# Both down projections as seven block products of 2x2 blocks

## The chip, the cores and the metric

The program runs on one core of a Trainium2 chip. Its metric is the time of one execution in microseconds (us) of the device, as the median over runs. Engine names in the profile: PE is TensorE's matmuls, PEld its weight loads, DVE VectorE, ACT ScalarE, POOL GpSimd, SP the queue that issues the transfers.

## The reference, cut to what matters

One step of a decoder with two layers: a gated linear recurrence, then an attention layer, each followed by an MLP. The MLP is all that the change touches:

```python
def sq_relu_mlp(x, w_up, w_down):
    h = jax.nn.relu(x @ w_up)
    return (h * h) @ w_down
...
h = h + sq_relu_mlp(rmsnorm(h, p["norm_mlp"][layer]), p["w_up"][layer], p["w_down"][layer])
```

The model width is 1024, the hidden width 4096, and there are 1048 tokens (16 meta, 1024 of the prompt, 8 decoded). So `w_up` is 1024x4096 and `w_down` 4096x1024, in fp32, for each of the two layers.

## The kernel before, in words

Activations lie transposed: a tile holds 128 features on the partitions and the tokens along the free axis, `k.h` has 8 such tiles of 1050 columns (1048 tokens and two of padding). Every fp32 product is made of three matmuls on a high and a low part of each operand (`ORDER`: high by low, low by high, high by high). A high part is a rounded copy, made by ACT or POOL, and a low part is the fp32 value less the high part, made by DVE or POOL.

The class `Mlp` holds both halves of one layer's MLP. Its up projection is already done as seven block products: the tokens are split into two halves of 524 columns (`HALF`), the weights into 2x2 blocks, and for each of 16 pairs of output tiles (`PAIRS`) seven products of 24 matmuls with 262 columns each (`QUARTER`) take the place of eight. DVE forms the weight sums (`sum_weights`, L1966), ACT their high parts (L1647), POOL their low parts (L1614), and the results pass through PSUM, DVE (L1990, L1976) and ACT to a ring of four tiles, from which SP stores them to `kept_a` in DRAM (L1511). While this runs, the residual lies in `kept_h` in DRAM, since the weights of every odd pair use the memory of `k.h`; SP brings it back at the end (`load_h`, L1519).

The down projection is a plain product. Its 32 rows of tiles are taken in 8 groups of four (`GROUPS`). For each group SP loads four tiles of `kept_a` (`load_a`, L1516) and four weight blocks of 128x1024 (`load_down`, L213). ACT and DVE split the activations (L1666, L2080), POOL the weights (L171, L173). TensorE then makes the 8 output tiles one after another, each of 36 matmuls with 350 columns (`products`, L232), and DVE adds each tile from PSUM to the residual (`add`, L2094). Two PSUM slots of three banks take turns.

What lies at the ends: the last product of the up projection (the pair's P3) is followed at once by the first matmul of the down projection. After the down projection of layer 0 comes the block `latents`, which needs the residual normalised: ACT squares each residual tile and makes its high part, DVE sums the squares (L291) and makes the low part (L297). No engine starts on `latents` before all engines have ended the block before. After the down projection of layer 1 comes `finish`, which turns the residual and scales it.

The waits are written out by hand with counting semaphores, and each engine works through its own list in order: an instruction that waits holds up everything behind it on that engine. The seven products have the same names in both projections: P1 takes A11 and B11, P2 A12 and B21, P3 S4 and B22, P4 A22 and T4, P5 S1 and T1, P6 S2 and T2, P7 S3 and T3, where A are blocks of weights, S sums of them, B blocks of activations and T differences of them.

Of the kernel before, what the change touches and what calls it, by code (L numbers as in the profile page):

```python
# [6 lines left out]
F32 = mybir.dt.float32  # L7
F32R = mybir.dt.float32r
# [217 lines left out]
def products(nc, outs, w, x, tiles, nk):  # L226


    for t in tiles:
        for a, b in ORDER:  # L230
            for c, out in enumerate(outs):
                last = nc.tensor.matmul(out, w(a, t), x(b, t, c), start=(t == 0 and (a, b) == ORDER[0]),  # L232
                                        stop=(t == nk - 1 and (a, b) == ORDER[-1]))
    return last
# [1013 lines left out]
def first_product(k, pe, n, g, slot, g_slot, x, x0, nk, width, norm=None):  # L1248


    if k.w_held:
        pe.sem_inc(k.w_used, 1)
    pe.wait_ge(k.w_split, n + 3)
    pe.wait_ge(k.g_free, g - 1)
    for t in range(nk):
        if norm and t == nk - 1:
            norm()
        pe.wait_ge(k.x_ready, x0 + t + 1)
        last = products(k.nc, banks(k, g_slot), w_parts(k, slot, width), x, (t,), nk)
    last.then_inc(k.g_done, 1)  # L1260
    k.w_held = True
# [47 lines left out]
FIRST_X, LATER_X = ("B11", "B21", "T2", "T1"), ("T3", "T4", "B22")  # L1309
# [54 lines left out]
TOTALS = {"up_done": len(PRODUCT), "early_out": len(EARLY_OUT), "taken": len(TAKEN), "quarter": len(QUARTERS),  # L1364
          "squared": len(QUARTERS), "a_stored": 16 * len(QUARTERS) // RINGS, "raw_in": 16 * PAIRS, "summed": len(SUM),
          "w_high": len(WEIGHT), "w_ready": len(WEIGHT), "x_exact": len(EXACT_X), "x_high": len(HIGH_X),
          "x_low": len(LOW_X), "sq_there": len(SQUARE), "sq_summed": len(SQUARE), "norm_done": 2, "rooted": 2,
          "scaled": 2, "h_kept": 16 * (KD - 1), "h_back": 16, "a_in": 16 * GROUPS, "a_hi_there": GROUP * GROUPS,
          "a_ready": GROUP * GROUPS, "cleared": 6}


class Mlp:
# [4 lines left out]
    def __init__(self, k, layer, latent_next=False):  # L1377
# [17 lines left out]
        self.a_in = [sem(f"a_in{j}") for j in range(GROUP)]  # L1395
        self.a_hi_there, self.a_ready, self.cleared = sem("a_hi_there"), sem("a_ready"), sem("a_cleared")
        self.w0, self.g0 = k.n_w, k.n_g
        self.w_next, self.g_last = self.w0 + W_GROUP * GROUPS, self.g0 + (GROUPS - 1) * G_GROUP
        self.sq_next, self.x_next = k.n_sq, k.n_x
        k.n_w += W_GROUP * GROUPS  # L1400
        k.n_g += G_GROUP * GROUPS
# [8 lines left out]
    def place(self, first_at, later_at, tail_at, ua, x_hi, x_lo, g_before):  # L1410
# [103 lines left out]
    def load_a(self, sp, g, j, buffer):  # L1514
        src = self.k.kept_a[bass.ds(g * GROUP + j, 1), :, 0:2 * HALF].rearrange("o p n -> (o p) n")
        sp.dma_start(self.a_raw[buffer][:, j, 0:2 * HALF], src).then_inc(self.a_in[j], 16)  # L1516

# [3 lines left out]
    def load_down(self, sp, n, g, j):  # L1521
        load_block(self.k, sp, n, j % 2, GROUP, 2 * P,
                   rows_of(self.down, GROUP, j * 2 * P, 2 * P, g * (GROUP * P)))

    def sp(self, sp, final):
# [25 lines left out]
        for i in range(2, PAIRS):  # L1551
# [10 lines left out]
            if i == PAIRS - 1:  # L1562
                sp.wait_ge(self.up_done, self.at("up_done", PRODUCT["P2", i]))
                for j in range(GROUP):
                    self.load_a(sp, 0, j, 0)
            self.store(sp, "C11", i)
            if i == PAIRS - 1:
                sp.wait_ge(self.up_done, self.at("up_done", PRODUCT["P3", i - 1]))
                for j in range(2):
                    self.load_down(sp, w0 + j, 0, j)  # L1570
# [3 lines left out]
        for t, x in enumerate(("P6", "P5", "P7")):  # L1574
            sp.wait_ge(self.up_done, self.at("up_done", PRODUCT[x, last]))
            self.load_h(sp, t + 1)
        self.store(sp, "C22", last)
        sp.wait_ge(self.up_done, self.at("up_done", PRODUCT["P4", last]))
# [3 lines left out]
        for t in (5, 6):  # L1582
            self.load_h(sp, t)
        self.store(sp, "C12", last)
        self.load_down(sp, w0 + 2, 0, 2)
# [3 lines left out]
        def step(g, buffer):  # L1589
            for j in range(GROUP):  # L1590
                self.load_a(sp, g + 1, j, buffer)
            self.load_down(sp, self.w_at(g) + 3, g, 3)
            for j in range(3):
                self.load_down(sp, self.w_at(g) + 4 + j, g + 1, j)

        step(0, 1)
        with sp.Fori(0, GROUPS // 2 - 1) as i:
            for half in range(2):
# [2118 lines left out]
```

## Time and profile before

| what | value |
|---|---|
| median of 3 runs | 2910.08 us (2908.8 to 2920.09) |
| span of the profiled execution, first to last instruction | 2905.2 us |
| PE busy / DVE busy / ACT busy / POOL busy | 95% / 50% / 28% / 25% |
| HBM read and written | 204.66 MB and 59.57 MB |
| down projection of layer 0 in the profile | from 1064.40 us |
| down projection of layer 1 in the profile | last add from 2877.52 us |

The profiled execution's time is told as its span; its whole time is not given apart from it. The median less the span is 4.9 us. A share of busy time is a mean over the whole span; matmuls overlap each other, so that PE's busy time shows where it stood still rather than how fast it went.

### The profile page before, as it was taken

To read this page: it belongs to the slowest core of one execution; us is meant where nothing else is said; L and a number is where in the kernel's file an instruction comes from. 1 tells how busy PE (TensorE), PEld (TensorE's weight loads), DVE (VectorE), ACT (ScalarE), POOL (GpSimd) and SP (SyncE) were. 2 spreads that over 40 slices of the span, in tenths; PEclk is the share of its full clock that TensorE was granted. 3 is DMA by queue.
4 is the path that set the end of the run, shared out by engine and by line. 5 is a ranking of instruction groups with operands and counts; after the bars stand their busy time and mean duration, and the time that the engine had idled before them with its cause. 6 is when DMAs were issued, how large, how long until landed. Compare 5 with 4: busy or idle time off the path is not lost. (4 is left out here: it accounts for less than half of the span.)

```text
span 2905.2 us, 54265 instructions
## 1 busy us (share of the span) xinstructions
PE 2771.3 (95%) x22530; PEld 2627.8 (90%) x22530; DVE 1453.9 (50%) x2072; ACT 799.9 (28%) x1350; POOL 734.9 (25%) x533
## 2 busy tenths in 40 slices
PE   6999999989899999999998999899999999999997
PEld 6989889978899999999997988767798999999997
DVE  6566665557643433334546666355466344424243
ACT  3122222223433330110213444333234333210101
POOL 2100000013444433323321010012134443333231
PEclk9999999999999999999999999899999999999998
DMA  4111111122233352232111010466222333532222
GB/s 113 48 59 54 54 54 54 45 84 83 89 107 108 99 203 90 93 104 73 50 40 32 30 31 31 158 249 258 66 96 93 107 100 111 189 103 80 102 73 74
DMA packets 244473, 267.48 MB, mean 92 GB/s; under 512 B 26320, under 2 KB 204288, under 8 KB 242208
## 3 DMA queue, kind: packets, MB, share of 16 engines
q1 hardware_dynamic: 208896, 207.34, 21.9%
q0 software_dynamic: 4608, 41.95, 3.7%
q10 hardware_dynamic: 30752, 14.99, 2.0%
q8 instruction: 175, 2.87, 0.4%
q14 instruction: 42, 0.34, 0.0%
HBM read 204.66 MB, written 59.57 MB: 91 GB/s over the span
## 5 line engine op out<-in xcount | busy, mean ns | idle before, releaser
L2094 DVE TENSOR_TENSOR h<-h,G 128x1050 f32<-128x1050 f32 x120 | 149.7, 1247 | 440.1 <-PE G L232 440.1
L232 PE MATMUL G<-a_hi,w_hi 128*128 128x350 f32 x1536 | 331.1, 323 | 0.0
L232 PE MATMUL G<-a_lo,w_hi 128*128 128x350 f32 x1536 | 331.0, 323 | 0.0
L232 PE MATMUL G<-a_hi,w_lo 128*128 128x350 f32 x1536 | 330.5, 323 | 0.0
L232 PEld LDWEIGHTS G<-a_hi,w_hi 128*128 128x128 f32 x1536 | 262.8, 189 | 0.0
L171 POOL CAST w_hi<-w_raw 128x1024 fp32r<-128x1024 f32 (+2 forms) x84 | 77.2, 919 | 731.4 <-PEq L1245 477.9
L232 PEld LDWEIGHTS G<-a_hi,w_lo 128*128 128x128 f32 x1536 | 262.0, 189 | 0.0
L232 PEld LDWEIGHTS G<-a_lo,w_hi 128*128 128x128 f32 x1536 | 261.3, 189 | 0.0
L1795 PE MATMUL G<-T_lo,wS_hi 128*128 128x262 f32 x768 | 220.4, 287 | 10.1 <-DVE T_lo L1951 10.1
L1795 PE MATMUL G<-T_hi,wS_hi 128*128 128x262 f32 x768 | 219.4, 286 | 0.0
L1795 PE MATMUL G<-T_hi,wS_lo 128*128 128x262 f32 x768 | 219.0, 285 | 0.0
L1666 ACT ACTIVATE a_hi<-a_raw 128x1048 fp32r<-128x1048 f32 x64 | 68.5, 1080 | 510.6 <-DMA a_raw<-kept_a 510.6
L1614 POOL TENSOR_TENSOR wA_lo<-wA_raw,wA_hi 128x512 fp32r<-128x512 f32 x92 | 121.8, 1325 | 339.6 <-DVE wS_raw L1966 295.4
L232 PE MATMUL G<-h_x_lo,w_hi 128*128 128x350 f32 x768 | 178.4, 341 | 13.8 <-DVE h_x_lo L294 10.1
L173 POOL TENSOR_TENSOR w_lo<-w_raw,w_hi 128x1024 fp32r<-128x1024 f32 (+2 forms) x84 | 188.3, 2242 | 6.7
L1614 POOL TENSOR_TENSOR wS_lo<-wS_raw,wS_hi 128x512 fp32r<-128x512 f32 x128 | 167.7, 1332 | 53.6 <-ACT wS_hi L1647 53.6
L232 PE MATMUL G<-h_x_hi,w_lo 128*128 128x350 f32 x768 | 165.6, 324 | 0.0
L232 PE MATMUL G<-h_x_hi,w_hi 128*128 128x350 f32 x768 | 165.3, 323 | 0.0
L1795 PEld LDWEIGHTS G<-T_lo,wS_hi 128*128 128x128 f32 x768 | 146.0, 190 | 11.9 <-DVE T_lo L1951 11.3
L232 PEld LDWEIGHTS G<-h_x_lo,w_hi 128*128 128x128 f32 x768 | 126.4, 190 | 25.9 <-issue 16.5
L1795 PEld LDWEIGHTS G<-T_hi,wS_lo 128*128 128x128 f32 x768 | 146.1, 190 | 0.0
L1795 PEld LDWEIGHTS G<-T_hi,wS_hi 128*128 128x128 f32 x768 | 146.0, 190 | 0.0
(445 smaller groups left out, 6300.0 us busy)
## 6 DMA issues: line engine op xcount, KB each, us to landing
kept_a<-ring SPq DMA_DIRECT2D x128, 262.0 KB, 2.7
a_raw<-kept_a SPq DMA_DIRECT2D x64, 524.0 KB, 5.3
w_raw<-in_w_down SPq DMA_DIRECT2D x64, 512.0 KB, 3.5
wA_raw<-in_w_up SPq DMA_DIRECT2D x96, 256.0 KB, 3.4
wS_raw<-in_w_up SPq DMA_DIRECT2D x32, 256.0 KB, 3.8
kept_h<-h SPq DMA_DIRECT2D x14, 525.0 KB, 6.8
h<-kept_h SPq DMA_DIRECT2D x14, 525.0 KB, 6.7
w_raw<-in_hg_wq SPq DMA_DIRECT2D x8, 512.0 KB, 4.2
```

What stands on the lines that cost most here:

```text
L171: nc.gpsimd.tensor_copy(high, raw).then_inc(k.w_hi_done, 1)
L173: nc.gpsimd.tensor_tensor(low, raw, high, ALU.subtract).then_inc(k.w_split, 1)
L232: last = nc.tensor.matmul(out, w(a, t), x(b, t, c), start=(t == 0 and (a, b) == ORDER[0]), stop=(t == nk - 1 and (a, b) == ORDER[-1]))
L1614: nc.gpsimd.tensor_tensor(self.low_of(x, p)[:, :, :], self.w_raw[p % 2][x][:, :, :], self.w_hi[p % 2][x][:, :, :], ALU.subtract).then_inc( ...
L1666: nc.scalar.activation(self.a_hi[buffer][:, j, at], self.a_raw[buffer][:, j, at], copy).then_inc(self.a_hi_there, 1)
L1795: last = nc.tensor.matmul(self.bank(slot, c), w[u][:, j, :], moving[v][:, j, c * QUARTER:(c + 1) * QUARTER], start=(first and j == 0 and ( ...
L2094: nc.vector.tensor_tensor(h, h, tile(k, (g0 + t) % 2), ALU.add).then_inc(k.g_free, 1)
```

## The change

The down projection of both layers is made of seven block products too. Its 32 rows of tiles are taken in 4 groups of eight (`D_GROUPS`). In a group the rows are paired into blocks 1 and 2, the 8 output tiles into four pairs u = 0 to 3 (`D_UNITS`), the tokens into two halves. For each group and u there are seven products of 24 matmuls with 262 columns: 112 products in a layer, called steps 0 to 27 of each group here. Four PSUM slots, one for each u, are held; after every product DVE adds the slot to one half of one residual tile, and for five of the seven the slot simply goes on accumulating or is begun anew (`GOES_ON`). Weight pieces (128 x 4 x 128) sit in a ring of 12 (`D_SLOTS`); SP refills a slot when its product is done, ACT makes the high part `D_LEAD` = 4 products ahead, POOL the low part. The seven moving operands of a group are loaded again from `kept_a` (eight loads), DVE forms the four differences and the seven low parts by halves, ACT the high parts, at the steps that `down_refills` names. In layer 0 the norm's tiles are taken in the order `NORM_TILES`, four of them before the last product. Some semaphores of `latents` are cleared and given back. The unchanged parts and the deleted functions are left out below.

```diff
+D_GROUPS = D_FF // (2 * KH * P)
+D_UNITS = KD // 2
+D_SLOTS = 12
+D_LEAD = 4
+D_BANKS = ("b", "a0", "a1", "c")
+GOES_ON = {"P6": "P1", "P7": "P6", "P4": "P7", "P3": "P5"}
+RAW_OF = {"A12": ("A12",), "S1": ("A21", "A22"), "S4": ("A11", "A12"), "A11": ("A11",), "S2": (), "S3": ("A21",),
+          "A22": ("A22",)}
+NORM_TILES = (0, 2, 1, 3, 4, 6, 5, 7)
...
+def down_group(g):
+    out = [("P2", g, u) for u in range(D_UNITS)]
+    for products_of in (("P5", "P3"), ("P1", "P6", "P7", "P4")):
+        for a in (0, 2):
+            out += [(e, g, u) for e in products_of for u in (a, a + 1)]
+    return out
...
+    if n + D_LEAD < len(DOWN):
+        e, g, u = DOWN[n + D_LEAD]
+        out += {"P5": [(x, g, u) for x in ("S1", "S4a", "S4")], "P1": [("S3", g, u)], "P6": [("S2", g, u)]}.get(e, [])
...
+        if kind == "dve":
+            steps = (6, 6, 7, 7, 8, 9, 9, 10, 10, 11, 12, 12, 13, 14) if g == 0 else range(14)
+            names = [("exact", *x) for x in twice("T3", "T2")] + [("low", *x) for x in twice("B11")]
+            names += [("exact", *x) for x in twice("T4")] + [("low", *x) for x in twice("T2", "T3", "T4")]
+            out += [(s, (what, x, g, half)) for s, (what, x, half) in at_steps(at, steps, names)]
+            steps = (-1, -1, -1, -1, 0, 1, 2, 3) if g == 0 else (-7, -6, -12, -11, -9, -8, -5, -4)
+            names = [("low", *x) for x in twice("B21")] + [("exact", *x) for x in twice("T1")]
+            names += [("low", *x) for x in twice("T1", "B22")]
...
+FIRST_LOADS = [(x, 0) for x in ("B21", "T1", "T1b", "B22", "B11", "T2", "T3", "T4")]
+LATER_LOADS = [((g - 1) * D_STEPS + s, (x, g)) for g in range(1, D_GROUPS) for s, x in (
+    (12, "B21"), (13, "T1"), (14, "T1b"), (18, "B22"), (21, "B11"), (23, "T2"), (25, "T3"), (27, "T4"))]
...
     def sp(self, sp, final):
...
-                for j in range(GROUP):
-                    self.load_a(sp, 0, j, 0)
+                self.load_operand(sp, "B21", 0)
             self.store(sp, "C11", i)
...
+                for n in range(3):
+                    self.load_piece(sp, n)
+                sp.wait_ge(self.taken, self.at("taken", TAKEN["C11", i]))
+                self.load_piece(sp, 3)
             self.store(sp, "C12", i - 1)
         self.load_h(sp, 0)
+        for n in (4, 5):
+            self.load_piece(sp, n)
+        sp.wait_ge(self.up_done, self.at("up_done", PRODUCT["P6", last]))
+        self.load_h(sp, 1)
+        self.load_piece(sp, 6)
+        sp.wait_ge(self.up_done, self.at("up_done", PRODUCT["P5", last]))
+        for x in ("T1", "T1b"):
+            self.load_operand(sp, x, 0)
+        self.load_h(sp, 2)
+        self.load_piece(sp, 7)
+        sp.wait_ge(self.up_done, self.at("up_done", PRODUCT["P7", last]))
+        self.load_h(sp, 3)
         self.store(sp, "C22", last)
+        self.load_piece(sp, 8)
         sp.wait_ge(self.up_done, self.at("up_done", PRODUCT["P4", last]))
         self.load_h(sp, 4)
         self.store(sp, "C21", last)
         sp.wait_ge(self.up_done, self.at("up_done", PRODUCT["P3", last]))
+        self.load_h(sp, 6)
+        self.load_operand(sp, "B22", 0)
         self.store(sp, "C12", last)
+        self.load_piece(sp, 9)
+        self.load_h(sp, 5)
         for j in range(RINGS):
             sp.wait_ge(self.a_stored[j], self.at("a_stored", 16 * (4 * PAIRS // RINGS)))
+        for n in (10, 11):
+            self.load_piece(sp, n)
+        for x in ("B11", "T2", "T3", "T4"):
+            self.load_operand(sp, x, 0)
+        for n in range(len(DOWN)):
+            more = n + D_SLOTS < len(DOWN) and RAW_OF[down_weight(n + D_SLOTS)]
+            if more or of_step(LATER_LOADS, n):
+                sp.wait_ge(self.up_done, self.product_done(n))
+            if more:
+                self.load_piece(sp, n + D_SLOTS)
+            for x, g in of_step(LATER_LOADS, n):
+                self.load_operand(sp, x, g)
...
     def pe(self, pe):
...
+        def down_product(n):
+            e, g, u = DOWN[n]
+            x, slot = OPERANDS[e][1], n % D_SLOTS
+            pe.wait_ge(self.w_ready, self.at("w_ready", len(WEIGHT) + n + 1))
+            if e in GOES_ON:
+                pe.wait_ge(self.added, self.at("added", DOWN_AT[GOES_ON[e], g, u] + 1))
+            elif n >= D_UNITS:
+                before = {"P2": ("P4", g - 1, u), "P5": ("P2", g, u), "P1": ("P3", g, u)}[e]
+                pe.wait_ge(self.added, self.at("added", DOWN_AT[before] + 1))
+            half_product(x, {"hi": self.d_hi[slot], "lo": self.d_lo[slot]}, D_BANKS[u], e not in GOES_ON,
+                         [D_LOW[x, g, j // 2] if u in (0, 2) and j % 2 == 0 else None for j in range(KH)])
...
     def dve(self, dve):
...
         take("C22", last)
         take("C21", last)
+        for half in range(2):
+            exact_operand("T1", 0, half)
         take("C12", last)
+        normed = 0
+        for n in range(len(DOWN)):
+            add(n)
+            for x, g, u in down_sums(n):
+                sum_pieces(x, g, u)
+            refills(n)
+            if self.latent_next and n in (103, 104, 105, 107):
+                norm_tile(normed)
+                normed += 1
         if self.latent_next:
+            for i in range(normed, KD):
+                norm_tile(i)
```

A `sum_pieces` and a `low_operand` or `exact_operand` are each one DVE instruction with both inputs in SBUF, of 128x512 and 128x1048 elements; an `add` takes 128x524 from PSUM and SBUF.

## Rows read from the trace of the kernel before

**Rows 1.** The page: busy time of each engine, its share and instructions.

```profile
PE 2771.3 (95%) x22530; PEld 2627.8 (90%) x22530; DVE 1453.9 (50%) x2072; ACT 799.9 (28%) x1350; POOL 734.9 (25%) x533
```

**Rows 2.** What PE waited for, 1030 to 1470: total, times, longest.

```profile
PE G L232 <- PEq L563: 6.4, 1, 6.4
PE G L1795 <- ACT E L1655: 0.7, 1, 0.7
```

**Rows 3.** Groups of PE matmuls by line: count, busy, mean ns, idle before.

```profile
L232 PE MATMUL G<-a_hi,w_hi 128*128 128x350 f32 x1536 | 331.1, 323 | 0.0
L1795 PE MATMUL G<-T_lo,wS_hi 128*128 128x262 f32 x768 | 220.4, 287 | 10.1 <-DVE T_lo L1951 10.1
```

**Rows 4.** Timeline of PE and DVE: start, length, line, instruction, idle before.

```profile
1064.40 0.64 PE L232 MATMUL G<-a_lo,w_hi 128*128 128x350 f32 x3
...
1163.32 1.25 DVE L2094 TENSOR_TENSOR h<-h,G 128x1050 f32<-128x1050 f32 x1 [4.57 <-PE G L232]
...
1198.24 1.25 DVE L2094 TENSOR_TENSOR h<-h,G 128x1050 f32<-128x1050 f32 x1 [4.57 <-PE G L232]
...
1436.20 1.25 DVE L1284 TENSOR_TENSOR h<-h,G 128x1050 f32<-128x1050 f32 x1 [2.21 <-PE G L232]
```

**Rows 5.** Timeline of DVE in the up projection: the take of C21, six pairs apart.

```profile
899.91 0.70 DVE L1976 SCALAR_TENSOR_TENSOR ring<-G,rstd 128x524 f32<-128x524 f32 x1 [3.45 <-PE G L1795]
...
1022.77 0.70 DVE L1976 SCALAR_TENSOR_TENSOR ring<-G,rstd 128x524 f32<-128x524 f32 x1 [3.47 <-PE G L1795]
```

**Rows 6.** Timeline of SP's transfers at the switch from up to down.

```profile
1046.06 1.76 SPq L1516 DMA_DIRECT2D a_raw<-kept_a  x4
...
1060.63 0.34 SPq L1511 DMA_DIRECT2D kept_a<-ring  x1
...
1064.59 0.82 SPq L1519 DMA_DIRECT2D h<-kept_h  x2
```

**Rows 7.** Transfers by line, 1048 to 1080: KB each, us to landing.

```profile
h<-kept_h SPq DMA_DIRECT2D x7, 525.0 KB, 7.2
a_raw<-kept_a SPq DMA_DIRECT2D x4, 524.0 KB, 6.2
```

**Rows 8.** Stretches: length, busy of PE, PEld, DVE, ACT, POOL, clock, DMA share, GB/s.

```profile
900.00:920.00 20.00, 20.00 (x167) 20.00 (x166) 8.16 (x11) 7.40 (x13) 8.83 (x7) 1.00 0.33 107
...
1048.00:1052.00 4.00, 4.00 (x35) 4.00 (x34) 1.44 (x4) 0.97 (x3) 0.00 (x0) 1.00 1.02 368
...
1060.00:1064.00 4.00, 4.00 (x35) 4.00 (x34) 0.70 (x1) 1.25 (x2) 3.92 (x3) 1.00 1.03 404
...
1440.00:1460.00 20.00, 17.43 (x91) 16.66 (x92) 5.14 (x7) 1.14 (x1) 8.22 (x7) 0.84 0.42 96
```

**Rows 9.** Instructions by line: duration ns min/median/max, first and last start.

```profile
L1990 DVE TENSOR_TENSOR ring<-G,E x64: 692/703/704, 743.5 to 2506.0; 128x524 f32<-128x524 f32 x64
L1976 DVE SCALAR_TENSOR_TENSOR ring<-ring,rstd x96: 697/1055/2162, 753.3 to 2506.8; 128x524 f32<-128x524 f32 x96
L2080 DVE TENSOR_TENSOR a_lo<-a_raw,a_hi x64: 1234/1243/3452, 1053.6 to 2814.6; 128x1048 fp32r<-128x1048 f32 x64
L1614 POOL TENSOR_TENSOR wS_lo<-wS_raw,wS_hi x128: 1275/1292/1768, 713.7 to 2479.4; 128x512 fp32r<-128x512 f32 x128
```

**Rows 10.** Timeline of DVE and POOL: runs of like instructions are merged.

```profile
904.24 1.89 DVE L1966 TENSOR_TENSOR wS_raw<-wS_raw,wA_raw 128x512 f32<-128x512 f32 x3
906.77 1.35 DVE L1976 SCALAR_TENSOR_TENSOR ring<-ring,rstd 128x524 f32<-128x524 f32 x1
...
906.27 1.29 POOL L1614 TENSOR_TENSOR wA_lo<-wA_raw,wA_hi 128x512 fp32r<-128x512 f32 x1 [10.37 <-DVE wS_raw L1966]
...
1053.56 4.73 DVE L2080 TENSOR_TENSOR a_lo<-a_raw,a_hi 128x1048 fp32r<-128x1048 f32 x4 [2.98 <-ACT a_hi L1666]
```

**Rows 11.** Timeline at the end of layer 0's down projection.

```profile
1440.85 1.25 DVE L297 TENSOR_TENSOR xg_lo_a<-h,xg_hi_a 128x1050 fp32r<-128x1050 f32 x1
...
1442.57 1.21 PE L232 MATMUL G<-xg_lo_a,w_hi 128*128 128x350 f32 x3 [6.41 <-PEq L563]
```

More of the change, by code:

```diff
@@ L223, with products @@
 ORDER = (("hi", "lo"), ("lo", "hi"), ("hi", "hi"))
-def products(nc, outs, w, x, tiles, nk):
+def products(nc, outs, w, x, tiles, nk, begin=0, end=None):
+    end = nk - 1 if end is None else end
     for t in tiles:
@@ L1254, in first_product @@
     pe.wait_ge(k.g_free, g - 1)
-    for t in range(nk):
-        if norm and t == nk - 1:
+    tiles = tiles or tuple(range(nk))
+    for i, t in enumerate(tiles):
+        if norm and i == nk - 1:
             norm()
-        pe.wait_ge(k.x_ready, x0 + t + 1)
-        last = products(k.nc, banks(k, g_slot), w_parts(k, slot, width), x, (t,), nk)
+        pe.wait_ge(k.x_ready, x0 + i + 1)
+        last = products(k.nc, banks(k, g_slot), w_parts(k, slot, width), x, (t,), nk, tiles[0], tiles[-1])
     last.then_inc(k.g_done, 1)
@@ L1308 @@
 SUMS = ("S1", "S3", "S2", "S4")
-FIRST_X, LATER_X = ("B11", "B21", "T2", "T1"), ("T3", "T4", "B22")
+FIRST_X, LATER_X = ("B21", "B11", "T1", "T2"), ("T3", "T4", "B22")
 LAST_WEIGHT_AT = ("A11", "A12", "S2", "S1", "S3", "A22", "S4")
@@ new lines, in twice, with down_refills @@
+def twice(*names):
+    return [(x, half) for x in names for half in range(2)]
+def down_refills(kind):
+    out = []
+    for g in range(D_GROUPS):
+        at = g * D_STEPS
+        if kind == "dve":
[6 more added lines that the diff above has]
+            names += [("low", *x) for x in twice("T1", "B22")]
+            out += [(max(at + s, -1), (what, x, g, half)) for s, (what, x, half) in zip(steps, names)]
+        else:
+            steps = (6, 7, 7, 8, 8, 9, 10, 11) if g == 0 else (2, 3, 4, 5, 6, 7, 9, 10)
+            out += [(s, (x, g, half)) for s, (x, half) in at_steps(at, steps, twice("B11", "T3", "T2", "T4"))]
+            steps = (-1, -1, -1, -1, 1, 2) if g == 0 else (-14, -13, -11, -10, -8, -7)
+            out += [(max(at + s, -1), (x, g, half)) for s, (x, half) in zip(steps, twice("B21", "T1", "B22"))]
+    return sorted(out, key=lambda x: x[0])
@@ new lines @@
+D_HIGH = {x: len(HIGH_X) + n for x, n in counted(*[x for _, x in D_ACT]).items()}
+D_LOADED = [16 * sum(len(RAW_OF[down_weight(m)]) for m in range(n % D_SLOTS, n + 1, D_SLOTS)) for n in range(len(DOWN))]
+D_SLOT_LOADS = [16 * sum(len(RAW_OF[down_weight(m)]) for m in range(j, len(DOWN), D_SLOTS)) for j in range(D_SLOTS)]
+OPERAND_LOADS = {"B21": ("B21", "lo", "B21"), "T1": ("B12", "lo", "T1"), "T1b": ("B11", "hi", "T1"), "B22": ("B22", "lo", "B22"),
+                 "B11": ("B11", "lo", "B11"), "T2": ("B22", "lo", "T2"), "T3": ("B12", "lo", "T3"), "T4": ("B21", "lo", "T4")}
@@ L2116, in dve @@
-        with dve.Fori(0, GROUPS // 2 - 1) as i:
-            for half in range(2):
-                group(i * 2 + 1 + half, 2 - half)
-        if self.latent_next:
-            norm = (self.residual, None, self.square, self.x_hi, self.x_lo, k.rstd[:, :], self.sq_next, self.x_next)
-            for t in range(KD):
-                add_tile(k, dve, g_last + t, (g0 + t) % 2, t)
-                if t:
-                    norm_dve_tile(k, dve, t - 1, *norm)
-            norm_dve_tile(k, dve, KD - 1, *norm)
-        else:
-            for t in range(KD):
-                add(g_last, t)
+        normed = 0
```

346 lines of the change are left out of this document (201 added, 145 removed).

## Prediction

> **What bounds the kernel now.** I read the page first: TensorE is busy for 95% of the span and no other engine for more than half of it [rows 1]. Busy time does not say how fast it goes, so the list of PE's waits comes next: over the whole down projection of layer 0 and both its ends PE waits 0.7 us for ScalarE at the switch, and 6.4 us behind it [rows 2]. The down projection is one unbroken row of matmuls. The groups of matmuls come after them: the down projections use 350 columns, the up projection 262 [rows 3], and both kinds can be timed in this trace. Output tiles of 36 matmuls follow each other at (1198.24 - 1163.32) / 6 = 5.82 us [rows 4], 161.7 ns a matmul. In the up projection six pairs of 168 matmuls take 1022.77 - 899.91 = 122.86 us [rows 5], 2.925 us for a product of 24, 121.9 ns a matmul. VectorE, GpSimd and the transfers all have slack in both [rows 8]. So PE's own pace bounds the stage, and a change that spares it columns is paid for, until something else is late.
>
> **What the change removes.** A layer's down projection lasts from 1064.40 to its last add at 1436.20 [rows 4], 371.8 us. In its place stand 112 products of exactly the up projection's form; at 2.925 us they take 327.6 us. The difference is 44.2 us, 88.4 us for both layers. That the shape goes at this pace is shown by 32 pairs of the same code; I put no bounds on it.
>
> **The switch from up to down.** Its clock here is zero when the last pair's P2 is done and SP starts to load (1046.06); the last P3 ends at 1064.5 [rows 6], so step n should start at 18.4 + 2.925 n. Until now four loads of 524 KB and seven of 525 KB lie here [rows 7]. Now an operand is 4 x 262 = 1048 KB and a weight piece 256 KB, and the weights are read twice. In SP's order B21 comes first, and from it to T3, the operand that DVE needs at step 6, lie six operands (T1, T1b, B22, B11, T2, T3: 6288 KB), five stores of 262, seven residual tiles of 525 and twelve pieces, of which P5's and P3's have two loads each (20 x 256): 16,393 KB. The transfer engines are full at 368 to 404 GB/s at this place before [rows 8], while 512-byte rows in the up projection move 107 GB/s at a third of the engines' time, 324 GB/s if they were full. I take 358 GB/s, 350 KB a us. B21 is through at 3.0, T3 at 3.0 + 16,393 / 350 = 49.8, and, with 2 us for a transfer's start and signal (6.2 to 7.2 us to landing [rows 7] are mostly queue), seen at 51.8. DVE asks for it after step 6, at 38.9. It stands in DVE's list ahead of all later adds, so what is late next is not T3's product but the PSUM slots.
>
> From 51.8 DVE does two differences for T3 and two for T2 (1.18 us each, four such passes in 4.73 us [rows 10]) and adds 7 and 8 (0.70 us [rows 9]): 57.9. That add releases step 10, due at 47.7. Then it goes on without a pause: up to add 12 there are six more operand passes (1.18), four sums (1.89 / 3 = 0.63 [rows 10]) and four adds, 12.4 us, to 70.3, where step 14 is due at 59.4; two passes and add 13 follow at 73.4, and step 15 is due at 62.3. So the first group ends 11 us late by plain durations. From 51.8 on DVE runs 16 instructions with two SBUF inputs beside GpSimd; such an instruction has a median of 1055 ns against a least of 697 in the up projection [rows 9], 0.36 us lost, 5.8 us for 16. The clock I leave out: after PE stood still for 6.4 us the trace shows 0.84 granted as the mean of 20 us [rows 8, 11], a mix of the levels 1.2 and 2.4 GHz, but here DVE sets the pace until PE is warm again. I take 17 us a layer, 34 in all. Bounds: with 390 GB/s and nothing lost, 7 us; with 324 GB/s and GpSimd's eight passes of 1.29 us [rows 9] paid in full, 26 us.
>
> **The later groups.** Transfers: 32 loads of 256 KB and 8 of 1048 KB are 16.6 MB (in KB of 1024) in 28 x 2.925 = 81.9 us, 207 GB/s, against 368 and more at full use [rows 8]; T3 is asked for at step 25 and needed after step 28, and the 5.8 MB issued from step 21 on take 16.5 us of the 20.5. Hidden. ScalarE makes 28 copies of a piece and 14 half operands, as light as now. VectorE has 28 adds (0.70), 20 sums (0.63) and 22 operand passes (1.18): 58.3 us of 81.9. But 14 of the passes and 16 of the sums fall in steps 0 to 13: 9.8 + 10.1 + 16.5 = 36.4 us of 41.0, and the 0.36 us lost beside GpSimd bring it to 41.4. In the two steps with three sums it falls 1.7 us behind; P3 of a u starts one product after its P5, so 2.925 - 0.70 - 0.1 for the handoff = 2.1 us are free. I take 1.5 us a group, for six groups 9 us. Bounds: nothing, if the losses fall where PE is not waiting; 3.7 us if GpSimd's 14 passes shut out every such instruction, since 26.6 + 18.1 = 44.7 us must then go one after another in 41.0.
>
> The row behind this: a scaling of the ring started 0.50 us after a GpSimd pass and took 1.35 us in place of 0.70; that pass ended 0.79 us after it started [rows 10]. By the Trainium skill, "SBUF — State Buffer", section "Who interferes with whom", a VectorE instruction with two SBUF inputs contends with a GpSimd instruction that reads SBUF, and the later one blocks until the first is finished. The row agrees for VectorE, nearly the whole overlap being lost. By the rule alone the six groups would pay 6 x 3.7 = 22 us where I take 9.
>
> **The ends.** In layer 0 PE now stands for 6.41 us before `latents` [rows 11]: one add and two norm tiles of two passes on DVE, then 0.47 us from the end of the last pass (1442.10) to the next matmul. After the change four norm tiles follow the last add: 0.70 + 4 x 2 x 1.18 + 0.47 = 10.6 us, 4.2 more. Bounds: nothing more, if two tiles are done while PE works, and 8.6, if two passes meet GpSimd's gain and split as one a_lo pass of 3452 ns did [rows 9]. In layer 1 the last add is 0.70 in place of 1.25 us: 0.5 less. The cleared semaphores lie on GpSimd between blocks, and their cost I put at nothing: GpSimd stands idle there longer than a few instructions take. The first product's own operand B21 is loaded 18.4 us ahead and takes 5 us to land and some 5 to split (two passes on ScalarE, two on DVE), so the first steps are covered; without that cover it would be 10 us.
>
> **The sum.** -88.4 + 34 + 9 + 4.2 - 0.5 = -41.7 us. It is made against the profiled span of 2905.2 us, which gives 2863.5; the median of the three runs is 4.9 above this span, which I take to stay. So 2868 us.
>
> **The rivals.** *Nothing else is late.* The queue runs at 390 GB/s or over and DVE's losses fall into its slack: -88.4 and the ends, 2825 us. For it speaks the 404 GB/s row; against it the order of loads, with T3 behind 16 MB.
>
> *VectorE beside GpSimd is the bound in every burst.* 26 us at each switch, 3.7 in six groups, 8.6 at the end: -88.4 + 52 + 22 + 8.6 - 0.5 = -6, 2904 us; with a plain 17 us at the switches it is 2886. For it speaks the 0.36 us lost in the median; against it, that adds from PSUM keep their length (692 to 704 ns) [rows 9]. The rule of the Trainium skill named above would make this the likelier case.
>
> *Slower.* VectorE pays all of GpSimd's time in all 28 steps of a group: 58.3 + 28 x 1.29 = 94.4 us a group, 377.6 a layer, 5.8 above today; with the end of layer 0, 2926 us. It decides from 92.9 us a group, that is when 34.7 of GpSimd's 36.1 us are lost. Steps 14 to 27 speak against it, where DVE has 8 passes and 4 sums in 41 us.
>
> That the products do not shorten can't be: their pace stands in the trace.
>
> **How the numbers follow.** The forecast has 0.57, with 2840 to 2895 as its own range from its bounds; nothing late 0.17; VectorE bound in bursts 0.18; slower 0.08. The bound of 0.5% is 14.6 us, about what three runs from 2908.8 to 2920.09 can tell. Faster than 2895.5: the first two and a third of the third, 0.80. Within: the rest of the third, 0.12. Slower 0.08. The range 2834 to 2898 leaves out "nothing late" below, and above the slower case and the upper end of the third, but holds what lies between them and the forecast.
>
> **What would show it.** A product at 2.93 us in the later groups, and a down projection of 327 us plus its stalls. At the switch, DVE idle until an operand has landed, PE waiting for an add of DVE at steps 6 to 16, about 17 us in all. Two-input passes on DVE at over 1.5 us in steps 0 to 13, with PE waits of one to two us. About 10.6 us idle before `latents`. Wrong: no PE wait at the switch (the queue is faster than I take it), or PE waits in every step of a group (VectorE is the bound).

## The result, and the profile after

The changed kernel takes 2893.27 us (2892.43 to 2894.79, four runs) beside 2909.44 for the kernel before: ratio 0.9939, 95% interval 0.9923 to 0.9955. It is faster by 16.2 us where 41.7 were forecast; 2893 lies inside the range, 25 us above the predicted time. The profiled execution has a span of 2891.2 us.

The page and PE's list of waits from 1030 to 1470 us (total, times, longest) answer to [rows 1, 2]:

```profile
PE 2704.9 (94%) x23298; PEld 2554.2 (88%) x23298; DVE 1730.5 (60%) x2428; ACT 969.4 (34%) x1622; POOL 900.5 (31%) x629
```

```profile
PE G L233 <- PEq L564: 10.5, 1, 10.5
PE G L1960 <- issue: 9.5, 6, 3.5
PE G L1960 <- DVE h L2268: 5.6, 3, 1.9
PE M L1960 <- issue: 4.8, 4, 2.5
PE M L1960 <- DVE T_lo L2231: 4.6, 2, 2.6
```

The one row of matmuls is broken now. PE has lost 66 us of busy time [rows 1], and part of it came back as waits, in the down projection and behind it. Where they lie is seen from three timelines.

**The switch.** PE, DVE, ACT and SP in layer 0 (start, length, instruction, idle before and what ended it), and the stretches of ten us with the granted clock, the transfers' share and GB/s in the last columns:

```profile
1047.06 0.37 SPq L1636 DMA_DIRECT2D B_raw<-kept_a  x1
...
1059.76 0.39 PE L1960 MATMUL G<-T_lo,wA_hi 128*128 128x262 f32 x1 [1.02 <-ACT E L1786]
1061.45 0.93 SPq L1636 DMA_DIRECT2D T_raw<-kept_a  x1
...
1072.51 2.41 DVE L2227 TENSOR_TENSOR T_raw<-T_raw,T_second 128x1048 f32<-128x1048 f32 x2 [8.72 <-DMA T_second<-kept_a]
...
1081.38 0.36 PE L1960 MATMUL M<-T_lo,d_hi 128*128 128x262 f32 x1 [2.60 <-DVE T_lo L2231]
1085.18 0.59 PE L1960 MATMUL M<-T_lo,d_hi 128*128 128x262 f32 x1 [2.03 <-DVE T_lo L2231]
...
1085.47 1.08 ACT L1799 ACTIVATE B_hi<-B_raw 128x1048 fp32r<-128x1048 f32 x1 [7.32 <-DMA B_raw<-kept_a]
...
1101.09 2.41 DVE L2227 TENSOR_TENSOR T_raw<-T_raw,T_raw 128x1048 f32<-128x1048 f32 x2 [3.09 <-DMA T_raw<-kept_a]
...
1108.23 0.36 PE L1960 MATMUL G<-B_lo,d_hi 128*128 128x262 f32 x1 [2.52 <-issue]
...
1122.73 0.36 PE L1960 MATMUL M<-T_lo,d_hi 128*128 128x262 f32 x1 [2.53 <-issue]
```

```profile
1076.00:1086.00 10.00, 5.38 (x38) 4.91 (x38) 9.46 (x12) 1.84 (x4) 1.70 (x1) 0.84 1.08 383
1086.00:1096.00 10.00, 9.15 (x52) 8.85 (x52) 9.18 (x10) 3.79 (x7) 7.49 (x4) 0.64 0.95 327
1096.00:1106.00 10.00, 9.71 (x80) 9.50 (x79) 6.88 (x8) 6.26 (x8) 4.94 (x3) 1.00 1.10 357
```

T3 is seen 54.0 us after B21's load was issued (51.8 predicted). But T1, whose arrival the prediction does not time, holds DVE up for 8.72 us first, and B22 holds ACT up for 7.32 us ahead of the next weight piece. So PE waits before T3 is there (the 2.60 and 2.03 us shown, 0.97 and 0.85 beside them) as well as behind it (2.52 and 2.53 us). "issue" is idle time whose end the profile puts down to nothing; here DVE's late adds are the likely cause. The transfers are at or near their full share (0.95 to 1.10) in these thirty us. After PE's waits of 2.60 and 2.03 us the granted clock of the next ten us is 0.64, a mix of the 1.2 and 2.4 GHz levels.

**A later group.** DVE and POOL at the start of the second group of layer 0, and PE's wait:

```profile
1168.49 0.70 DVE L2268 TENSOR_TENSOR h<-h,M 128x524 f32<-128x524 f32 x1 [2.23 <-PE M L1960]
...
1169.90 0.69 DVE L2258 TENSOR_TENSOR d_raw<-d_raw,d_raw 128x512 f32<-128x512 f32 x1
1170.62 0.69 DVE L2258 TENSOR_TENSOR d_raw<-d_raw,d_spare 128x512 f32<-128x512 f32 x1
1171.23 2.33 DVE L2227 TENSOR_TENSOR T_raw<-T_raw,T_raw 128x1048 f32<-128x1048 f32 x1
1173.49 0.69 DVE L2268 TENSOR_TENSOR h<-h,G 128x524 f32<-128x524 f32 x1
...
1170.73 1.73 POOL L1745 TENSOR_TENSOR d_lo<-d_raw,d_hi 128x512 fp32r<-128x512 f32 x1 [9.03 <-DVE d_raw L2258]
...
1188.84 0.36 PE L1960 MATMUL G<-B_lo,d_hi 128*128 128x262 f32 x1 [1.88 <-DVE h L2268]
```

The second of the step's three sums (done at 1170.59) releases a POOL pass. It starts at 1170.73, while DVE's third sum runs, and ends at 1172.46. DVE's operand pass starts at 1171.23 and ends at 1173.56, 1.10 us after POOL's end: nearly all of its own 1.24 us ran only once POOL was through. So a step with three sums and a pass takes 1173.49 - 1168.49 = 5.0 us, and there are four of them (steps 0, 1, 4 and 5) where PE needs a product's 2.925 us. PE then waits for one of the late adds, 1.88 us. The second and third groups come to a mean of 85.7 us in layer 0 and 86.5 in layer 1, in place of 28 x 2.925 = 81.9.

**The last group of layer 0.** DVE's norm passes, POOL's work on the next block's weights, and PE:

```profile
1405.61 2.32 DVE L2279 TENSOR_TENSOR xg_lo_a<-h,xg_hi_a 128x1050 fp32r<-128x1050 f32 x1
...
1410.10 2.94 DVE L2279 TENSOR_TENSOR xg_lo_a<-h,xg_hi_a 128x1050 fp32r<-128x1050 f32 x1
...
1414.97 3.44 DVE L2279 TENSOR_TENSOR xg_lo_a<-h,xg_hi_a 128x1050 fp32r<-128x1050 f32 x1
...
1401.33 7.74 POOL L1745 TENSOR_TENSOR d_lo<-d_raw,d_hi 128x512 fp32r<-128x512 f32 x5 [1.64 <-ACT d_hi L1808]
1409.02 2.91 POOL L201 TENSOR_TENSOR w_raw<-w_raw,g_kv 128x1024 f32<-128x1024 f32 x1
...
1408.64 0.56 PE L1960 MATMUL G<-T_lo,d_hi 128*128 128x262 f32 x1 [3.52 <-issue]
1419.12 0.36 PE L1960 MATMUL G<-T_lo,d_hi 128*128 128x262 f32 x1 [2.03 <-issue]
1441.55 1.21 PE L233 MATMUL G<-xg_lo_a,w_hi 128*128 128x350 f32 x3 [10.51 <-PEq L564]
```

Four norm tiles stand between products 103 and 107, ahead of adds that PE's products need; their passes grow to 3.44 us. The profile names no releaser for the two waits inside the group ("issue"); that they are for these adds is read from the order of DVE's list, and the run with the norm later bears it out. The last group's adds span 91.2 us in place of 27 x 2.925 = 79.0: it loses 12.2 us, against 3.8 for groups two and three of layer 0. If it would lose as much without the norm, 8.4 are the norm's. The gap behind it is 10.51 us (10.6 predicted).

The durations by line (min, median, max in ns; first and last start) answer to [rows 9]; the adds are those of layer 0, the others of both layers:

```profile
L2268 DVE TENSOR_TENSOR h<-h,G x84: 684/690/702, 1081.2 to 1431.1; 128x524 f32<-128x524 f32 x84
L2231 DVE TENSOR_TENSOR B_lo<-B_raw,B_hi x48: 1235/1766/2372, 1054.5 to 2802.8; 128x1048 fp32r<-128x1048 f32 x48
L2227 DVE TENSOR_TENSOR T_raw<-T_raw,T_raw x32: 1236/1736/2350, 1101.1 to 2808.0; 128x1048 f32<-128x1048 f32 x32
L1745 POOL TENSOR_TENSOR d_lo<-d_raw,d_hi x224: 1272/1736/2383, 1056.1 to 2847.0; 128x512 fp32r<-128x512 f32 x112
```

The adds, which take one input from PSUM, keep their 0.69 us; the passes with two SBUF inputs have a median of 1.74 to 1.77 for 1.24, and POOL's own pass grows from a median of 1.29 [rows 9] to 1.74.

**What the change came to.** A first group's loss is counted from the start of the up projection's last P4 to the first add of the second group, less 31 products of 2.925 us (P4, P3, 28 and one): 18.1 us in layer 0, 18.2 in layer 1, 36.3 in all. The six later groups lose 3.8, 3.8, 3.8 (taken for the last group of layer 0), 4.7, 4.5 and 4.1, in all 24.7, the norm another 8.4, the longer gap 4.1. With the prediction's two other terms, -88.4 + 36.3 + 24.7 + 8.4 + 4.1 - 0.5 = -15.4 us, beside -16.2 measured.

### The profile page after: what moved, and what is told of

Read it like the earlier page. It is cut to its first block and busy times, and to the rows that moved or that the text cites. A ratio compares the mean times of both kernels' runs of the same rounds, so it can differ in the third digit from the quotient of the medians.

```text
span 2891.2 us, 56353 instructions
## 1 busy us (share of the span) xinstructions
PE 2704.9 (94%) x23298; PEld 2554.2 (88%) x23298; DVE 1730.5 (60%) x2428; ACT 969.4 (34%) x1622; POOL 900.5 (31%) x629
## 5 line engine op out<-in xcount | busy, mean ns | idle before, releaser
L1745 POOL TENSOR_TENSOR d_lo<-d_raw,d_hi 128x512 fp32r<-128x512 f32 x224 | 401.9, 1813 | 335.7 <-DVE d_raw L2258 198.1
L1808 ACT ACTIVATE d_hi<-d_raw 128x512 fp32r<-128x512 f32 x224 | 131.1, 620 | 298.5 <-DVE d_raw L2258 296.4
L1960 PE MATMUL G<-T_lo,d_hi 128*128 128x262 f32 x768 | 221.1, 288 | 10.0 <-issue 5.5
L1960 PE MATMUL G<-T_hi,d_lo 128*128 128x262 f32 x768 | 220.5, 287 | 0.0
L1960 PE MATMUL G<-T_hi,d_hi 128*128 128x262 f32 x768 | 220.5, 287 | 0.0
L1960 PE MATMUL G<-B_lo,d_hi 128*128 128x262 f32 x576 | 166.9, 290 | 22.2 <-DVE h L2268 11.2
L2268 DVE TENSOR_TENSOR h<-h,G 128x524 f32<-128x524 f32 x168 | 116.4, 693 | 96.1 <-PE G L1960 95.8
L1960 PE MATMUL G<-B_hi,d_hi 128*128 128x262 f32 x576 | 165.8, 288 | 0.0
L1960 PE MATMUL G<-B_hi,d_lo 128*128 128x262 f32 x576 | 165.8, 288 | 0.0
L1960 PEld LDWEIGHTS G<-T_lo,d_hi 128*128 128x128 f32 x768 | 147.6, 192 | 11.2 <-issue 7.5
```

The lines of the kernel that those rows point to most:

```text
L1745: nc.gpsimd.tensor_tensor(self.d_lo[n % D_SLOTS][:, :, :], self.d_raw[n % D_SLOTS][:, :, :], self.d_hi[n % D_SLOTS][:, :, :], ALU.subtract ...
L1808: nc.scalar.activation(self.d_hi[n % D_SLOTS][:, :, :], self.d_raw[n % D_SLOTS][:, :, :], copy).then_inc(self.w_high, 1)
L1960: last = nc.tensor.matmul(self.bank(slot, c), w[u][:, j, :], moving[v][:, j, c * QUARTER:(c + 1) * QUARTER], start=(first and j == 0 and ( ...
L2268: nc.vector.tensor_tensor(side, side, self.both(D_BANKS[u]), ALU.add).then_inc(self.added, 1)
```

## The experiments

The theory: the later groups and the norm are lost to DVE's two-input passes, which take turns with POOL's reads; the first group is lost to operands that come late behind the bytes in the queue. The rivals: POOL itself is late with the low parts; DVE has too much work for the group; the order of DVE's list loses the first group. Each diff is against the changed kernel and cut to the main lines. "First" is the first group's loss in layers 0 and 1, "group" the mean of groups two and three of layer 0 (81.9 without loss), all in us. The kernel before had 2908 to 2910 in every comparison.

| kernel | median | ratio to before, interval | first | group |
|---|---|---|---|---|
| changed kernel | 2893.27 | 0.9939 [0.9923, 0.9955] | 18.1, 18.2 | 85.7 |
| e1_pool_writes | 2858.25 | 0.9825 [0.9803, 0.9847] | 15.8, 15.0 | 81.8 |
| e10_pool_writes_long | 2858.18 | 0.9831 [0.9814, 0.9847] | 14.3, 15.1 | 81.8 |
| e2_spread | 2880.51 | 0.9900 [0.9883, 0.9918] | 18.9, 18.5 | 83.4 |
| e3_norm_late | 2884.87 | 0.9918 [0.9897, 0.9938] | 18.8, 19.0 | 85.8 |
| e4_no_reload | 2881.56 | 0.9908 [0.9886, 0.9930] | 13.4, 12.7 | 85.8 |
| e5_t3_behind | 2897.51 | 0.9962 [0.9948, 0.9975] | 21.2, 20.7 | 86.1 |
| e6_t1_first | 2894.82 | 0.9949 [0.9934, 0.9964] | 18.9, 18.9 | 85.9 |
| e8_spread_norm_t3 | 2867.83 | 0.9861 [0.9843, 0.9879] | 19.1, 20.4 | 82.2 |
| e9_spread_norm_t3_t1 | 2865.08 | 0.9857 [0.9841, 0.9873] | 19.3, 20.0 | 82.2 |
| e12_spread_norm | 2862.48 | 0.9843 [0.9828, 0.9857] | 18.3, 17.7 | 82.2 |
| e11_all_no_reload | 2850.48 | 0.9804 [0.9784, 0.9824] | 14.1, 13.2 | 82.2 |
| e13_spread_norm_no_reload | 2850.45 | 0.9800 [0.9784, 0.9816] | 12.1, 11.1 | 82.2 |

### GpSimd writes without reading

```diff
-            nc.gpsimd.tensor_tensor(self.d_lo[...], self.d_raw[...], self.d_hi[...], ALU.subtract).then_inc(self.w_ready, 1)
+            nc.gpsimd.memset(self.d_lo[...].bitcast(F32), 0.0).then_inc(self.w_ready, 1)
```

> GpSimd's low pass of every weight piece of the down projection (224 of them) is replaced by a memset of the same tile, which reads nothing from SBUF; the pieces' low parts are left out (zero). Theory lock (VectorE instructions with two SBUF inputs stand still while a GpSimd pass reads SBUF): the low passes of VectorE come back to about 1.24 us from 1.55 to 1.76, the sums to 0.69, the waits of PE at P3 in steps 6, 7 and 10 of the later groups go, a later group takes 82 to 82.5 us in place of 85.7 (layer 0) and 86.5 (layer 1), the first group loses some 5 us less; in all 30 to 40 us less than the changed kernel's 2893, so 2853 to 2863. Rival, burst (VectorE's list is simply too long in steps 0 to 13, with or without GpSimd): waits and group times stay, within 5 us of 2893.

2858.25 us; the low parts of the weights are left out. DVE's passes by line, its first step of the second group of layer 0, and all that PE waits for from 1160 to 1412:

```profile
L2230 DVE TENSOR_TENSOR T_lo<-T_raw,T_hi x64: 1239/1243/1247, 1079.0 to 2788.9; 128x1048 fp32r<-128x1048 f32 x64
L2230 DVE TENSOR_TENSOR B_lo<-B_raw,B_hi x48: 1239/1243/1251, 1054.7 to 2769.0; 128x1048 fp32r<-128x1048 f32 x48
```

```profile
1166.12 0.70 DVE L2267 TENSOR_TENSOR h<-h,M 128x524 f32<-128x524 f32 x1 [2.23 <-PE M L1959]
...
1168.87 1.24 DVE L2226 TENSOR_TENSOR T_raw<-T_raw,T_raw 128x1048 f32<-128x1048 f32 x1
1170.03 0.69 DVE L2267 TENSOR_TENSOR h<-h,G 128x524 f32<-128x524 f32 x1
```

```profile
PE G L1959 <- issue: 3.9, 1, 3.9
```

Not one operand pass is longer than 1.25 us, the later groups lose nothing, and DVE's list is the same: it is not too much work for a group. The step with three sums and a pass takes 1170.03 - 1166.12 = 3.91 us in place of 5.0, longer than a product still, but without a wait of PE. The 3.9 us of waiting are in the last group, where the norm's passes still meet GpSimd's work on the next weights. But a memset takes 0.53 us, so that GpSimd was also sooner done. The second kernel splits it into twelve, one behind the other:

```diff
+            parts = [(j, c) for j in range(KH) for c in (0, 43, 86)]
+            for j, c in parts:
+                w = nc.gpsimd.memset(self.d_lo[...][:, j, c:min(c + 43, 128)].bitcast(F32), 0.0)
```

> GpSimd writes zeros to each piece's low part in twelve small memsets in place of one, so that it is busy with a piece about as long as with the subtraction, but reads nothing from SBUF (the pieces' low parts are left out). Theory (VectorE's two-SBUF-input passes are held up by a GpSimd instruction that reads SBUF): VectorE's passes stay at 1.24 us and the later groups at 82 us, as with one memset of 0.53 us: 2856 to 2864. Rival (what that kernel gained is GpSimd being through sooner, its pieces ready earlier): groups of 84 us or more, 2875 to 2893.

2858.18 us, the same. DVE's passes and one piece on POOL:

```profile
L2234 DVE TENSOR_TENSOR T_lo<-T_raw,T_hi x64: 1236/1243/1247, 1079.4 to 2790.1; 128x1048 fp32r<-128x1048 f32 x64
```

```profile
1182.87 0.89 POOL L1747 MEMSET d_lo<- 128x43 f32 x12 [3.00 <-DVE d_raw L2261]
```

A piece takes 0.89 us, 1.7 times the single memset though not the subtraction's 1.29, and neither the passes nor the time move. DVE's two-input instructions lie beside these memsets for 196 us in all (154 of the 336 overlap one), so that the two do meet. So a GpSimd that only writes does not lengthen them. That PE's waits went for this reason, and not because GpSimd was sooner done, these two kernels alone don't settle; the next ones keep the subtraction.

### Room for the passes

In the later groups no operand pass is left in steps 0, 1, 4 and 5, which have the three sums; they go into lighter steps, and two of ScalarE's high parts move with them.

```diff
-            steps = (...) if g == 0 else range(14)
+            steps = (...) if g == 0 else (2, 3, 3, 6, 7, 8, 6, 7, 9, 10, 11, 12, 13, 14)
```

> In the later groups no operand pass is put on VectorE at steps 0, 1, 4 and 5, where three weight sums are; they move to steps 2, 3, 6 to 14. Theory lock with burst (each pass beside GpSimd takes 1.7 to 2.3 us, and P3 waits because two such passes and six sums pile up): the P3 waits (0.75, 1.88 and 0.46 us) go, a group takes 82.5 to 83 us, six groups give 18 to 22 us, 2871 to 2875. Rival, plain throughput (VectorE with GpSimd has no time left in the first half of a group, so the wait only moves): P6 at steps 14 and 15 waits in place of P3, a group takes 85 to 86.5 us, 2887 to 2893.

2880.51 us, between the two theories' numbers: the groups fall from 85.7 to 83.4, and one PE wait of 1.2 to 1.3 us is left in each, where steps 6 and 7 now hold two passes. The order of the list, not the amount of work, makes over half of the loss.

```diff
-            if self.latent_next and n in (103, 104, 105, 107):
+            if self.latent_next and n in (107, 108, 109, 110):
```

> Layer 0's four norm tiles before the last add are put behind the adds of products 107 to 110 in place of 103, 104, 105 and 107, behind the last five piece passes and the split of the next weight block on GpSimd. Theory lock: the norm's passes take 1.25 us in place of 1.7 to 3.4, the PE waits of 3.5 and 2.0 us in the last group go and with them the lower clock there; the idle time before latents stays 10.5 us; 7 to 9 us less, 2884 to 2886. Rival, number of passes (two more passes in a step are too many whatever GpSimd does): PE waits move to the last four products, 0 to 3 us less.

2884.87 us, 8.4 less than the changed kernel and as the theory said: the two waits of 3.52 and 2.03 us in the last group are gone, its loss falls from 12.2 to 4.7 us, and the gap behind it grows from 10.51 to 11.35.

### The switch

Here SP's `load_h` does nothing and GpSimd sets the seven tiles to zero. The residual is left out of the result.

```diff
     def load_h(self, sp, t):
+        return
...
+            for x, t in cleared.get(n, ()):
+                pool.wait_ge(self.up_done, self.at("up_done", PRODUCT[x, PAIRS - 1]))
+                nc.gpsimd.memset(k.h[:, t, :], 0.0).then_inc(self.h_back[t], 16)
```

> The seven residual tiles are not brought back from DRAM at the switch but zeroed by GpSimd (the residual is left out of the result): 7 x 525 KB less in the queue ahead of T3. Theory queue (the switch waits for transfers): T1 and T3 are seen some 4 and 10 us earlier than 25.5 and 54.1 us after the last P2, the first group takes 90 to 92 us in place of 99.6 and 100.1, 15 to 20 us less in all, 2873 to 2878. Rival, VectorE at the switch (its passes beside GpSimd set the first group's pace): the operands come earlier but the first group gives at most 3 us, 2887 to 2893.

2881.56 us: 5 us a layer less, between the two. With 3.7 MB fewer in the queue DVE's wait for T3 is gone, that for T1 falls from 8.72 to 6.90, and ACT's for B22 from 7.32 to 1.59.

Then the order alone. In the first group T3 is asked for after product 9 (B11's low part stays behind T2, and ScalarE's high parts move along):

```diff
-            steps = (6, 6, 7, 7, 8, 9, 9, 10, 10, 11, 12, 12, 13, 14) if g == 0 else range(14)
+            steps = (9, 9, 10, 10, 10, 11, 11, 11, 12, 12, 13, 14, 15, 16) if g == 0 else range(14)
```

> Only the first group of each layer is changed: the difference T3, for which VectorE waits 3.09 us until its load is through, is asked for three products later, so that the adds of products 7, 8 and 9 no longer stand behind it in VectorE's list; the passes behind it move by one or two products. Theory (a wait that stands ahead of adds in the list is what costs): the loss of the first group falls from 18 to 13 to 15 us a layer, 6 to 10 us in all, 2883 to 2887. Rival (the switch is lost earlier, where VectorE waits 8.7 us for T1, and PE and VectorE only run behind that): less than 2 us, 2891 to 2895.

2897.51 us, slower than the changed kernel: the adds of products 7 to 9 are no longer held up, but PE's waits moved on to the low part of B11:

```profile
1119.87 0.56 PE L1960 MATMUL M<-B_lo,d_hi 128*128 128x262 f32 x1 [6.28 <-DVE B_lo L2231]
```

And T1 first, ahead of three pieces and a residual tile:

```diff
         self.load_h(sp, 0)
-        for n in (4, 5):
-            self.load_piece(sp, n)
-        sp.wait_ge(self.up_done, self.at("up_done", PRODUCT["P6", last]))
-        self.load_h(sp, 1)
-        self.load_piece(sp, 6)
         sp.wait_ge(self.up_done, self.at("up_done", PRODUCT["P5", last]))
         for x in ("T1", "T1b"):
             self.load_operand(sp, x, 0)
+        for n in (4, 6, 5):
+            self.load_piece(sp, n)
         self.load_h(sp, 2)
+        self.load_h(sp, 1)
```

> Only the order of the loads at the switch is changed: T1 and its second tile are issued as soon as their memory is free, ahead of three weight pieces and two residual tiles that now stand before them. VectorE should see T1 some 3 to 4 us sooner than at 1072.5. Theory (T1's lateness sets the first group): 3 to 4 us less a layer, 2885 to 2888. Rival (T3 sets it, whose bytes ahead are the same as before): T3 is seen at the same time, VectorE waits for it 3 to 4 us longer, less than 2 us in all, 2891 to 2895.

2894.82 us, no gain. T1 is seen 5.3 us sooner (3 to 4 forecast; 6.5 counted from the last P4), and the wait goes to what lands behind it. ACT stands 14.01 us for B22, which lies ahead of the next weight piece in its list; POOL and PE wait for that piece; then DVE waits for T3:

```profile
1067.23 2.41 DVE L2225 TENSOR_TENSOR T_raw<-T_raw,T_second 128x1048 f32<-128x1048 f32 x2 [2.26 <-DMA T_second<-kept_a]
...
1086.89 1.08 ACT L1797 ACTIVATE B_hi<-B_raw 128x1048 fp32r<-128x1048 f32 x1 [14.01 <-DMA B_raw<-kept_a]
...
1103.10 2.41 DVE L2225 TENSOR_TENSOR T_raw<-T_raw,T_raw 128x1048 f32<-128x1048 f32 x2 [3.67 <-DMA T_raw<-kept_a]
...
1090.44 0.59 PE L1958 MATMUL G<-T_lo,d_hi 128*128 128x262 f32 x1 [8.76 <-POOL d_lo L1743]
```

### Put together

Later groups with the passes at (2, 3, 3, 6, 7, 7, 9, 10, ... 16), the operands of the next group eight to one steps ahead, the norm late and T3 behind product 9; then T1 first besides.

> VectorE's operand passes of all groups are laid so that no step has three sums and a pass (later groups: none in the steps with three sums, the rest up to step 16; first group: T3 asked for after product 9), and the norm's four tiles wait for the last products. The theory that the later groups and the norm are lost to VectorE's two-SBUF-input passes, which take longer beside GpSimd, and can be given room: the later groups come to 82 to 83.5 us (from 85.7), 6 x 2.2 to 3.7 = 13 to 22 us, the norm's 8, the first groups 3 to 8 us together: 2857 to 2869. Rival (VectorE has no room in the group, and spreading only moves its lateness): groups of 84.5 and more, 2875 to 2885.

> The kernel with spread passes, late norm tiles and T3 behind product 9, and T1 loaded first besides. If both T1's and T3's lateness cost (each was behind the other), the two together give more than either alone: first group's loss 8 to 12 us a layer from 18, and 2850 to 2862. If only one of them matters, it is within 2 us of the better of the kernels that have only one.

2867.83 and 2865.08 us. The groups come to 82.2 us, so that nearly all of their loss and the norm's is got back, but the first groups lose 19 to 20 us with either: the expectation for both T1 and T3 failed. Hence the first group in the changed kernel's order again:

> Only the passes of the later groups are spread and the norm's tiles made later; the first group is that of the changed kernel, with T3 asked for after product 6. Since the kernel with T3 behind product 9 alone lost 21 us a first group (changed kernel 18), because the low part of B11 then came late, this should be 2 to 6 us below the kernel that has all three: 2862 to 2866, groups after the first at 82 to 82.5. Rival (the first group's order does not matter at all, since the transfers set it): 2867 to 2869.

2862.48 us, as expected, and the lowest median of the kernels that compute everything: 47 us below the kernel before, 31 below the changed one. In the same place as above, the first operand pass stands in the third step:

```profile
1168.93 0.70 DVE L2268 TENSOR_TENSOR h<-h,M 128x524 f32<-128x524 f32 x1 [1.07 <-PE M L1960]
...
1174.89 0.69 DVE L2268 TENSOR_TENSOR h<-h,G 128x524 f32<-128x524 f32 x1
1175.50 1.73 DVE L2227 TENSOR_TENSOR T_raw<-T_raw,T_raw 128x1048 f32<-128x1048 f32 x1
```

Passes still meet GpSimd (1.73 us here, up to 2.35 elsewhere), but the first two steps take 1174.89 - 1168.93 = 5.96 us in place of 2 x 5.0, and from 1160 to 1412 PE waits for nothing. GpSimd does the same subtractions as in the changed kernel, so that its own lateness is not what the later groups lost: it is the reading, at the steps where it meets the passes.

What is left is the switch. The two kernels without the residual's loads, T1 first, and T3 behind product 9 (e11) or in its old place (e13):

> The kernel with spread passes, late norm, T3 behind product 9 and T1 first, and with the seven residual tiles of each switch (3.7 MB) not brought back but zeroed by GpSimd (the residual is left out). Theory (the bytes ahead in the queue set the switch, whatever their order: the transfers run full at 360 to 384 GB/s until 1107): 3.7 MB are 10 us at that rate, PE's loss in the first group falls by 8 to 10 us a layer, 2845 to 2850. Rival (VectorE's list and the low clock set it): 2 to 5 us a layer as in the kernel changed in that alone, 2855 to 2862.

> As the kernel with spread passes and late norm, with T1 loaded first and the seven residual tiles of each switch not brought back but zeroed by GpSimd (the residual is left out); the first group's passes in the changed kernel's order. Theory (T1 and T3 are both late by the bytes ahead of them, each hidden behind the other, so that moving one alone gave nothing): both are early now, the first group loses 5 to 9 us a layer in place of 18, 2838 to 2848. Rival (VectorE's in-order list and the clock set most of the loss, whatever the transfers do): 11 us and more a layer, 2852 to 2860.

2850.48 and 2850.45 us. 3.7 MB fewer gave 15 us against the kernel with T1 first (5 to 7 a layer by its first groups), where 16 to 20 were expected; the first group still loses 11 to 14, and e13 ends 1.6 us below the rival's range, 2.5 above the theory's. Its T3 is seen only 4.3 us sooner than in the changed kernel (6.0 counted from the last P4); its stretch, and SP's waits from 1060 to 1110:

```profile
1096.75 2.41 DVE L2229 TENSOR_TENSOR T_raw<-T_raw,T_raw 128x1048 f32<-128x1048 f32 x2 [4.11 <-DMA T_raw<-kept_a]
```

```profile
1076.00:1086.00 10.00, 8.50 (x70) 8.29 (x69) 8.80 (x11) 3.60 (x5) 4.23 (x3) 1.00 0.85 270
```

```profile
SPq L1710 <- DMA kept_a<-ring: 6.1, 2, 3.3
```

The transfers are no longer full at 1076 to 1086. SP stands for 6.1 us (3.6 in the changed kernel) until the last stores to `kept_a` are through, and B11, T2 and T3 are issued behind them; ACT still waits 7.55 us for B22. So bytes are one part of the switch. That this chain (the last take of the up projection, its store, the loads) is another is read from the order; no run moved it alone.

## Why the prediction was wrong in size

- **The products.** 44.2 us a layer: right. Groups without loss come to 81.8 us (e1), 28 x 2.925 being 81.9.
- **The switch, 34 us.** 36.3: the size was right, the way to it only in part, so that the agreement is partly luck. T3's arrival was right to 2 us. But PE waits 6.45 us before T3 is there and 5.05 behind it, where the prediction had all of the loss behind it: that T1 and B22 are late before T3 was not in it. Nor did either of T1 and T3 bind alone: T3 further back in DVE's list, with B11's low part behind it, lost 3 us a layer, and T1 first gave nothing. Shown are 3 us a layer for GpSimd's reading (e1, e10), 5 for the residual's bytes (e4); 11 to 12 remain without those bytes (e13). How these divide between the wait for the last stores, the in-order lists of DVE and ACT and the lower clock stays open.
- **"I take 1.5 us a group, for six groups 9 us": the step that failed.** 24.7 us. The 1.7 us that were held against 2.1 us of slack are the plain durations of two steps with three sums, 2 x (0.70 + 3 x 0.63 + 1.18 - 2.925); the loss beside GpSimd, 0.36 us and the median of another stage, was counted only over fourteen steps together (36.4 to 41.4 us, which is 14 x 0.36, where 30 instructions with two SBUF inputs stand). Without GpSimd's reading the reasoning holds: in e1 two such steps fall 2 x (3.9 - 2.925) = 1.95 us behind, and PE waits for nothing. But in this list DVE's own sum releases GpSimd's pass just before the next DVE pass, so that they collide in every step that has three sums. The pass there pays 2.33 - 1.24 = 1.09 us, not 0.36: two steps fall 2 x (5.0 - 2.925) = 4.15 us behind, more than the 2.1 that are free, and that twice in a group (steps 0 and 1, 4 and 5; the prediction spoke of two steps).
- **The upper bound, 3.7 us a group.** Its number is close to the measured 3.8 to 4.7, by luck: it has GpSimd's 14 passes shut out 18.1 us of DVE's work in steps 0 to 13, and the thirty instructions there took 8.3 to 8.8 us longer than in e1. e12 bears this out: passes still lengthen there, at other steps, and a group loses 0.3 us. The 22 us that the prediction worked out from the rule in the Trainium skill, "SBUF — State Buffer", section "Who interferes with whom", are six times this bound. The rule itself held: the same section says that a GpSimd instruction that only writes SBUF doesn't contend in this way, and that a VectorE instruction with at most one SBUF input, outside its two-port modes, does not either; the passes beside memsets (1.243 us) and the adds (0.690 us) agree.
- **The norm in the last group: a term left out.** The prediction costed the four tiles behind the last add (10.6 us of gap, right) and put nothing on the four ahead of it. They cost 8.4 us by the count above; with them later (e3) the last group lost 7.5 us less and the kernel took 8.4 less.
- **The forecast as a whole.** The rival with VectorE as the bound in every burst, with a plain 17 us at each switch, gave 2886, the nearest of the cases. It had VectorE beside GpSimd as the cause; it lacked the norm ahead of the last add, and the 8.6 us that it put on the gap behind it measured 4.1. It had 0.18 where the forecast had 0.57. "Nothing late" and "slower" were rightly small.

## What to carry to other kernels

Before a loss of one engine beside another is averaged, look in the list for who releases whom: where an instruction started the other engine's pass and had a two-input pass of its own next, the two met every time here. Then take the bound in which the two go one after another, step by step, and lay the passes into steps that have room: that alone was worth 31 us here with the norm's tiles. Where the transfers were full for most of 50 us, moving one load forward moved the wait to another operand and another engine's list; fewer bytes gave 5 us a layer. Look through every engine's list for the operand that it stands for, not only through the list of the engine that seems to bind. The stores that the loads wait for are the next thing to try.

## What the runs showed of the hardware

GpSimd's subtraction is lengthened about as much as DVE's passes: its median is 1.29 us in the up projection of the kernel before and 1.74 in the down projection here. DVE's operand passes beside twelve memsets in a row don't lengthen (T_lo's 64 passes take 1.236 to 1.247 us), and its adds with one input from PSUM keep 0.69 us beside the subtraction. Two waits of PE of 2.60 and 2.03 us, within 6.4 us, were followed by ten us at a mean granted clock of 0.64.
